# RMSNorm sums of squares added on GpSimd before one matmul by ones, in an eight-core decoder trunk

## The chip, the cores and the metric

One Trainium2 chip; the same program runs on its 8 cores, each with its own prompt and 16 samples. The time is device microseconds of the slowest core; lower is better. A NeuronCore has TensorE (PE, with its weight loads as PEld), VectorE (DVE), ScalarE (ACT), GpSimd (POOL), SyncE (SP) and 16 DMA engines that all queues share.

## The reference

A four-layer trunk of width 1024, for one prompt of 2048 tokens and 16 single-token samples on each core. Every layer has two residual steps, each after an RMSNorm over the 1024 channels:

```python
def rmsnorm(x, g):
    xf = x.astype(jnp.float32)
    y = xf * lax.rsqrt(jnp.mean(xf * xf, axis=-1, keepdims=True) + EPS)
    return (y * g.astype(jnp.float32)).astype(x.dtype)
```

Even layers mix by a projection to four blocks of 512 channels (v, u, x, g): v and u go through chunked spatial gating, `u * (tril(W_s) v + b)` with eight heads of 128x128, x and g through a width-4 causal convolution, a gated linear recurrence (a = exp(...), h = a h + b) and a gelu gate; then an output projection (o) and the residual add. Odd layers mix by trailing means over 2, 4, 8 and 16 tokens, a map per channel group, a scale and the residual add. After each mixer comes the MLP, `square(relu(xn @ w1)) @ w2` with 4096 hidden channels. A final RMSNorm ends it. The states of convolution, recurrence and pooling are also returned.

## The kernel before

**Layout.** The residual stream X stays in SBUF as fp32, channels on partitions: eight chunks c of 128 channels by 2064 columns. Columns are tiles t = 0 to 3 of 512 prompt tokens and t = 4 with the 16 samples. Half g = 0 is t = 0 and 1, half g = 1 is t = 2, 3 and 4.

**Stages.** Stage s = 2l + g runs the mixer of layer l on half g, woven with the MLP of the half before (`mlp_of`). An MLP has 16 units: of each four, two are up-projections (into PSUM, relu by ACT to RT (4 buffers), square by POOL (three of four) or DVE (one of four) to HT), two down-projections (DVE adds PSUM to X). A place of 16 s + i is the start of unit i; units 0, 1, 4, 5, 8, 9, 12 and 13 are up-projections. Stage 0 has no MLP and stage 8 has the MLP alone, with the final norms. An MLP group is eight matmuls into one of four PSUM banks.

**Order of the work.** Each engine's program is a merge (`weave`) of generators that yield a place, a number in units; the order on each engine is fixed by these numbers when the program is built. Mixers get places from `place`, a piecewise linear map from step numbers (POINTS) to units (PACE, for each stage kind and for t even or odd), MLP norms from MLPN, the loads of x from XPL. An engine then runs strictly in its order and waits on semaphores; a place is an order, not a time.

**Norms.** There are 36 norms on 512-column tiles (4 mixer norms and 4 MLP norms for each of four layers, and 4 final ones) and 9 on the samples. In a big one, ACT squares each chunk of X to bf16 into one of four SQ buffers (L803; in layer 0's t = 0 and 1, POOL squares the odd chunks at L1635), PE multiplies by a 128x128 matrix of ones and accumulates the eight chunks in PSUM bank 7 (L492), which sums over the channels and gives the sum to all partitions; ACT takes Ln and Exp (L824, L827), and DVE writes the normed tile (L1142 for an MLP, L1160 and L1373 for mixers). The squares stand at places d c, the matmuls at d c + 2 d, the last at 9 d; d is 0.05 units in MLP norms and 0.1 in others. Square c waits until matmul c - 4 has freed its buffer.

**Weights.** 1 MB blocks (bf16, converted by the DMA from fp32) go through a ring of four buffers; POOL issues these loads (L1579), each waits for the last matmul of the block that held its buffer. The first four have no holder and wait for other things: the first for x of t = 0 (`dX[0]`), the second for both parts of x of t = 2 (`dX[3]`), the third (n == 2) for the landing of the second, the fourth for x of t = 3.

**Start.** SP issues, in order: x of t = 0 (2 MB), the raw spatial-gate matrices (WRAW in VTM), then for each of eight heads one load of its bias row to 64 partitions (BH, L1750) and one of its first matrix element (W0H, L1752), v_norm to all partitions (VNB, L1755), x of t = 1 (waits for x of t = 0), x of t = 2 in two parts (L1717; the second waits for t = 0's transposes), the samples' input and states, and, after t = 1's transposes, x of t = 3 and copies of old states. PE transposes x into X through PSUM (L463). Readers of BH, W0H and VNB wait for the last of the 17 loads, first at L1190.

**Odd mixers.** For each chunk DVE norms (L1373), adds shifted copies (L1388, one to four times), writes the window's mean minus the token to CAT (L1397); PE maps it (L652); POOL carries 15 columns from tile to tile (L1672, L1676).

## Time and profile before

| | us |
|---|---|
| median of 3 runs | 2502.12 |
| lowest and highest run | 2495.92, 2789.39 |
| the profiled execution | 2489.46 |
| span in that execution, slowest core (core 6) | 2487.0 |
| spans of the eight cores | 2463.4 to 2487.0 |
| PE busy, core 6 | 2379.4 (96%) |
| DVE busy | 1266.2 (51%) |
| ACT busy | 888.3 (36%) |
| POOL busy | 745.8 (30%) |

The page shows the slowest core. Times are from the first instruction's start; a group of instructions is named by its line of the kernel, its engine and the tiles that it writes and reads. PE's busy time comes from modelled ends of pipelined matmuls, so the distance from one matmul's start to the next says more than a duration. PEclk is the granted clock as a share of 2.4 GHz.

### The profile page before, as it was taken

Reading aid. Unit: us, or ns where it says so; the run is one execution under the profiler, and the core shown is the slowest. Engines: PE = TensorE matmul, PEld = TensorE weight load, DVE = VectorE, ACT = ScalarE, POOL = GpSimd, SP = SyncE. Lnnn points to the kernel's source line nnn. Section 1 sums busy time; section 2 is a strip of 40 time slices with the busy share of each in tenths; the row PEclk is TensorE's granted clock in tenths of the full one; section 3 lists DMA queues with packets and bytes.
Section 4 is the critical chain, followed back from the end, with each engine's and each line's share of the span. In section 5 each row is a group of like instructions: output and inputs, shape, how many; then the busy total and the mean of one; then the engine's idle time right before and its main releaser. Section 6 shows DMA issues by size and latency. Waiting matters only on the chain.

```text
span 2487.0 us, 40982 instructions; the slowest of 8 cores (2463.4 to 2487.0 us)
## 1 busy us (share of the span) xinstructions
PE 2379.4 (96%) x13426; PEld 1278.7 (51%) x13426; DVE 1266.2 (51%) x1957; ACT 888.3 (36%) x1615; POOL 745.8 (30%) x983
## 2 busy tenths in 40 slices
PE   5698999999999998999999999999999999999997
PEld 3233444446666444455565544445666544456664
DVE  3564555445754764454553554354773568243424
ACT  3553444423324232245244443443322323232222
POOL 2223223223332432243233322322333334133320
PEclk8677999999999998999999999999999999999997
DMA  9664657575444443456676576656544444445531
GB/s 216 94 103 67 96 75 103 85 120 82 71 77 69 69 68 57 69 80 91 90 98 93 78 99 91 92 83 108 77 72 71 69 68 71 68 68 102 103 52 69
DMA packets 200925, 212.23 MB, mean 85 GB/s; under 512 B 7864, under 2 KB 193376, under 8 KB 200692
## 3 DMA queue, kind: packets, MB, share of 16 engines
q0 software_dynamic: 187296, 185.87, 51.8%
q1 hardware_dynamic: 13140, 23.68, 3.2%
q8 instruction: 116, 1.90, 0.3%
q14 instruction: 85, 0.70, 0.1%
q10 hardware_dynamic: 288, 0.09, 0.0%
HBM read 386.56 MB, written 10.89 MB: 160 GB/s over the span
## 4 chain that ended last, share of the span: by engine, by line
PE 88%; DVE 3%; issue 3%; DMA 2%; ACT 2%; SPq 1%; POOL 0%; DVEq 0%; ACTq 0%; POOLq 0%
PE ps L698 69%; PE ps L629 5%; PE ps L492 2%; PE ps L552 2%; PE ps L577 2%; PE ps L529 2%; PE ps L610 2%; DMA ring<-w_in 1%; PE ps L652 1%; PE ps L518 1%; DMA XN<-x_p 1%; DVE TR L1388 1%; SPq L1750 0%; PE ps L594 0%; PE ps L560 0%
## 5 line engine op out<-in xcount | busy, mean ns | idle before, releaser
L698 PE MATMUL ps<-XN,ring 128*128 128x512 bf16 (+2 forms) x5120 | 935.6, 339 | 7.9 <-DVE XN L1142 7.1
L698 PE MATMUL ps<-HT,ring 128*128 128x512 bf16 (+3 forms) x5120 | 929.0, 340 | 2.9 <-POOL HT L1688 2.1
L698 PEld LDWEIGHTS ps<-XN,ring 128*128 128x128 bf16 x5120 | 500.0, 98 | 413.7 <-issue 15.9
L698 PEld LDWEIGHTS ps<-HT,ring 128*128 128x128 bf16 x5120 | 496.9, 98 | 408.8 <-issue 18.1
L1688 POOL TENSOR_TENSOR HT<-RT 128x512 bf16<-128x512 f32 (+2 forms) x480 | 456.5, 955 | 404.0 <-ACT RT L1012 397.7
L1012 ACT ACTIVATE RT<-ps 128x347 f32<-128x347 f32 (+2 forms) x640 | 325.5, 513 | 673.1 <-PE ps L698 644.4
L1461 DVE TENSOR_TENSOR X<-X,ps 128x512 f32<-128x512 f32 (+3 forms) x640 | 368.4, 582 | 282.5 <-PE ps L698 276.8
L1579 POOL DMA_DIRECT2D ring<-ffn_w x128 | 116.2, 908 | 662.2 <-PE ps L698 521.8
L1468 DVE TENSOR_TENSOR HT<-RT 128x512 bf16<-128x512 f32 (+2 forms) x160 | 103.4, 646 | 391.5 <-ACT RT L1012 391.0
L803 ACT ACTIVATE SQ<-X 128x512 bf16<-128x512 f32 x272 | 161.5, 622 | 147.2 <-PE ps L492 108.2
L1388 DVE TENSOR_TENSOR TR<-TR 128x526 f32<-128x526 f32 (+3 forms) x160 | 137.3, 858 | 12.9 <-POOL TR L1672 3.0
L1277 DVE TENSOR_TENSOR X<-X,ps 128x512 f32<-128x512 f32 x64 | 44.0, 688 | 138.4 <-PE ps L629 138.4
L995 ACT ACTIVATE X<-X,DV 128x512 f32<-128x512 f32 x64 | 46.0, 719 | 184.8 <-DVE TR L1373 184.8
L629 PE MATMUL ps<-CAT,ring 128*128 128x512 bf16 x448 | 108.5, 390 | 0.3 <-ACT TR L935 0.3
L492 PE MATMUL ps<-SQ,ONES 128*128 128x512 bf16 x288 | 98.3, 389 | 5.7 <-POOL SQ L1635 2.7
L1142 DVE SCALAR_TENSOR_TENSOR XN<-X,VECT,TR 128x512 bf16<-128x512 f32 (+1 forms) x80 | 75.7, 968 | 0.7 <-ACT TR L827 0.7
L1676 POOL COPY PCAR<-TR 128x15 f32<-128x15 f32 x64 | 24.4, 382 | 165.3 <-DVE TR L1373 163.4
L629 PEld LDWEIGHTS ps<-CAT,ring 128*128 128x128 bf16 x448 | 44.7, 100 | 53.9 <-issue 10.8
L1579 POOL DMA_DIRECT2D ring<-w_in x32 | 29.3, 917 | 133.2 <-PE ps L698 39.7
L552 PE MATMUL ps<-XNT,ring 128*128 128x512 bf16 x224 | 55.9, 395 | 8.7 <-DMA ring<-w_in 8.2
L1160 DVE SCALAR_TENSOR_TENSOR XNT<-X,VECT,RS 128x512 bf16<-128x512 f32 x56 | 48.5, 907 | 30.9 <-ACT RS L827 30.5
L1245 DVE SCALAR_TENSOR_TENSOR TR<-XBUF,VECT,TR 128x512 f32<-128x512 f32 x84 | 63.9, 815 | 0.0
(227 smaller groups left out, 1633.5 us busy)
## 6 DMA issues: line engine op xcount, KB each, us to landing
ring<-ffn_w POOLq DMA_DIRECT2D x128, 1024.0 KB, 9.2
ring<-w_in POOLq DMA_DIRECT2D x32, 1024.0 KB, 10.9
ring<-w_out POOLq DMA_DIRECT2D x16, 1024.0 KB, 8.7
y_p<-XBUF SPq DMA_DIRECT2D x32, 256.0 KB, 2.5
HT<-x_p SPq DMA_DIRECT2D x2, 2048.0 KB, 12.7
XN<-x_p SPq DMA_DIRECT2D x1, 2048.0 KB, 11.7
XNT<-st_pool SPq DMA_DIRECT2D x4, 480.0 KB, 8.8
pool_s<-st_pool SPq DMA_DIRECT2D x2, 896.0 KB, 15.7
```

Of the source, the lines that this page charges most:

```text
L492: handle.matmul(ps[:, :], ONES[:], SQ[:, c % 4, :], start=(c == 0), stop=(c == 7)).then_inc(*mNorm.up((kind, l, t, c)))
L552: mm = handle.matmul(ps[:, :], W[:, k, j * 128:(j + 1) * 128], xnt(l, t)[:, k, :], start=(k == 0), stop=(k == 7))
L629: mm = handle.matmul(ps[:, :], W[:, k, mi * 128:(mi + 1) * 128], cat(l, t)[:, k, :], start=(k == 0), stop=(k == 7))
L698: mm = handle.matmul(PS[b][:, 0:N], W[:, k, mi * 128:(mi + 1) * 128], rhs, start=(k == 0), stop=(k == 7))
L803: f(SQ[:, c % 4, :], X[:, c, c0:c0 + N], AF.Square).then_inc(*aSq.up((kind, l, t, c)))
L1012: f(RT[n % 4][:, 0:N], PS[bank_of[("mlp", 0, key)]][:, 0:N], AF.Relu).then_inc(*aRelu.up(key))
L1142: stt(XN[:, c, c0:c0 + N], X[:, c, x0:x0 + N], VECT[:, gain:gain + 1], rsf(l, 3 * g)[:, c0:c0 + N], op0=ALU.mult, op1=ALU.mult).then_inc(* ...
L1388: tt(nxt[:, off + sh:527], cur[:, off + sh:527], cur[:, off:527 - sh], ALU.add).then_inc(*vWin.up((l, t, c, step)))
L1461: tt(X[:, m, c0:c0 + N], X[:, m, c0:c0 + N], PS[bank_of[("mlp", 1, key)]][:, 0:N], ALU.add).then_inc(*vY.up(key))
L1468: tt(HT[:, m, col:col + N], r, r, ALU.mult).then_inc(*vH.up(key))
L1579: handle.dma_start(out=RING[i][:], in_=src).then_inc(*dRing[i].up(key))
L1688: handle.tensor_tensor(HT[:, m, col:col + N], r, r, ALU.mult).then_inc(*kH.up(key))
```

## The change

Thirty of the 36 big norms are summed in another way (`summed`; left out are mixer and MLP norms of layer 0's t = 0 and 1, and final norms of t = 2 and 3). ACT squares chunk 0 into a new fp32 tile ACC and chunks 1 to 7 into two fp32 tiles SQF, which lie over the four bf16 SQ buffers. POOL adds each square into ACC (seven adds of 128x512, the last one written as bf16 to SQ), each waiting for the square and for the add before it. PE then does one matmul by ones, at the place of the former eighth one, after the last add. Square c waits for add c - 2; the first squares of such a norm wait for the matmul of the norm before.

The vectors of the spatial gate are loaded in 11 loads, not 17: VNB, then for each half of the partitions one load of BH for four heads and four of W0H; in layer 0 these stand behind x of t = 1 and 2 in SP's order. The first ring loads wait for other things: the second for x of t = 1, the third for x of t = 2. The transposes of t = 1, 2 and 3 have new places (1.4, 2.5, 2.5), and PACE and MLPN have new numbers.

```diff
--- before.py
+++ after.py
@@ -41,30 +41,30 @@
 
 POINTS = (0, 1.1, 2.05, 3.05, 4.05, 5, 6.05, 7.05, 8)
 PACE = {
-    (0, 0): [0, 1.1, 2.05, 3.05, 3.65, 5, 5.95, 8.6, 9.2],
-    (0, 1): [2.8, 4.5, 6.2, 6.95, 8.0, 8.8, 10.1, 11.8, 12.45],
-    (1, 0): [0.0, 0.4, 1.2, 1.6, 1.65, 4.65, 5.6, 5.7, 6.95],
-    (1, 1): [2.05, 5.75, 6.7, 7.4, 7.45, 8.75, 11.45, 12.35, 13.3],
-    (2, 0): [0, 0.3, 1.2, 1.45, 1.5, 3.25, 4.4, 5.4, 6.35],
+    (0, 0): [0, 1.1, 2.05, 3.05, 3.45, 5.4, 5.95, 8.65, 9.2],
+    (0, 1): [2.8, 4.5, 6.0, 7.25, 8.0, 8.6, 9.9, 11.6, 12.45],
+    (1, 0): [0.0, 0.75, 1.3, 1.6, 1.65, 4.5, 5.6, 5.7, 6.95],
+    (1, 1): [2.05, 5.75, 6.7, 7.4, 7.45, 8.75, 11.45, 12.3, 13.35],
+    (2, 0): [0, 0.9, 1.25, 1.45, 1.5, 3.25, 4.4, 5.4, 6.35],
     (2, 1): [5.3, 5.9, 7.15, 7.85, 7.95, 10.7, 12.6, 13.2, 14.15],
-    (3, 0): [0, 0.35, 2.1, 2.3, 2.5, 4.2, 5.9, 6.1, 7.05],
-    (3, 1): [5.3, 7.4, 7.95, 8.95, 9.0, 10.75, 12.55, 12.95, 13.9],
-    (4, 0): [0.2, 1.25, 2.65, 4.95, 5.85, 6.0, 7.05, 8.05, 9.0],
-    (4, 1): [4.6, 5.7, 7.45, 9.25, 10.25, 11.2, 12.25, 13.25, 14.2],
-    (5, 0): [0, 1.1, 2.0, 3.85, 5.25, 5.8, 6.85, 7.85, 8.8],
-    (5, 1): [5.1, 6.2, 7.65, 9.15, 10.25, 11.2, 12.25, 13.25, 14.2],
+    (3, 0): [0, 1.35, 2.1, 2.3, 2.5, 4.2, 5.9, 6.1, 7.05],
+    (3, 1): [5.3, 7.4, 7.95, 8.95, 9.0, 10.75, 12.55, 12.95, 13.5],
+    (4, 0): [0.05, 1.35, 2.85, 4.8, 5.8, 5.95, 7.0, 8.0, 8.9],
+    (4, 1): [4.45, 6.0, 7.6, 8.95, 10.3, 11.25, 12.3, 13.3, 14.45],
+    (5, 0): [0.05, 1.75, 2.95, 4.8, 6.35, 6.7, 7.75, 8.75, 9.7],
+    (5, 1): [3.7, 5.65, 7.5, 9.1, 10.25, 11.2, 12.3, 13.3, 14.25],
 }
 
 MLPN = {
-    0: [11.75, 12.25, 14.25, 13.05],
-    1: [12.6, 13.1, 14.6, 14.55],
-    2: [12.95, 14.5, 15.2, 15.1],
-    3: [13.1, 13.9, 14.7, 14.5],
-    4: [12.8, 13.6, 14.3, 14.2],
-    5: [10.8, 13.05, 14.05, 13.95],
+    0: [11.6, 12.1, 14.15, 13.05],
+    1: [12.3, 12.9, 14.4, 14.3],
+    2: [13.1, 14.5, 15.2, 15.1],
+    3: [13.1, 14.25, 14.8, 14.65],
+    4: [11.35, 14.55, 15.25, 15.15],
+    5: [10.7, 13.05, 13.3, 14.0],
 }
 
-XPL = [-9, 1.6, 1.7, 2.5]
+XPL = [-9, 1.4, 2.5, 2.5]
 DC0, DHC0, DHBA0, DHBX0, DPBS0 = 0, 8, 16, 24, 32
 
 
@@ -146,6 +146,7 @@
         XBR = sb("XBUF", [128, 4 * 516], F32)
         TR = sb("TR", [128, 4096], F32)
         SQ = sb("SQ", [128, 4, 512], BF16)
+        ACC = sb("ACC", [128, 512], F32)
         XCB = [sb(f"XCB{i}", [128, 512], BF16) for i in range(2)]
         RS = sb("RS", [128, 512], F32)
         IDENT = sb("IDENT", [128, 128], F32)
@@ -185,6 +186,7 @@
         XNT = XNTR[:, :].rearrange("p (c n) -> p c n", c=8)
         T1 = [HTR[:, 1024 * i:1024 * (i + 1)].bitcast(F32) for i in range(8)]
         XCB1 = [RT[i][:, 0:256].bitcast(BF16) for i in range(2)]
+        SQF = [SQ[:, 2 * i:2 * i + 2, :].rearrange("p a b -> p (a b)").bitcast(F32) for i in range(2)]
         XNT1 = XNR[:, 0:4096].rearrange("p (c n) -> p c n", c=8)
         CAT1 = XNR[:, 4096:8192].rearrange("p (c n) -> p c n", c=8)
         SPT = [XNTR[:, 2048 * h:2048 * (h + 1)].bitcast(F32) for h in range(2)]
@@ -206,8 +208,8 @@
         EPS1 = CONSTS[:, 0:1]
 
 
-        kConst, kMask, kWbd, kZero, kPow, kXcar, kHcar, kPin, kPcar, kH, kSq = [sem(n) for n in (
-            "kConst", "kMask", "kWbd", "kZero", "kPow", "kXcar", "kHcar", "kPin", "kPcar", "kH", "kSq")]
+        kConst, kMask, kWbd, kZero, kPow, kXcar, kHcar, kPin, kPcar, kH, kSq, kAcc = [sem(n) for n in (
+            "kConst", "kMask", "kWbd", "kZero", "kPow", "kXcar", "kHcar", "kPin", "kPcar", "kH", "kSq", "kAcc")]
         mTr, mNorm, mV, mU, mS, mX, mGate, mG, mO, mPool, mSel, mH, mY = [sem(n) for n in (
             "mTr", "mNorm", "mV", "mU", "mS", "mX", "mGate", "mG", "mO", "mPool", "mSel", "mH", "mY")]
         aVec, aCopy, aSq, aRs, aV, aVs, aU, aXb, aXcb, aGate, aDecay, aG, aBias, aRelu = [sem(n) for n in (
@@ -371,16 +373,25 @@
             for c in range(8):
                 x_ready(eng, kind, l, t, c)
 
+        def summed(kind, l, t):
+
+            return t < 4 and not (l == 0 and t < 2) and not (kind == "fin" and t >= 2)
+
         def sq_free(eng, kind, l, t, c):
 
-            if c >= 4:
-                eng.wait_ge(mNorm, (kind, l, t, c - 4))
-                return
             n = norms.index((kind, l, t)) - 1
             while n >= 0 and norms[n][2] == 4:
                 n -= 1
-            if n >= 0:
-                eng.wait_ge(mNorm, (*norms[n], c + 4))
+            before = norms[n] if n >= 0 else None
+            if summed(kind, l, t):
+                if c >= 3:
+                    eng.wait_ge(kAcc, (kind, l, t, c - 2))
+                elif before and (c or summed(*before)):
+                    eng.wait_ge(mNorm, (*before, 7))
+            elif c >= 4:
+                eng.wait_ge(mNorm, (kind, l, t, c - 4))
+            elif before:
+                eng.wait_ge(mNorm, (*before, 7 if summed(*before) else c + 4))
 
         def place_of_x(t, c):
 
@@ -482,6 +493,13 @@
                     for c in range(8):
                         mm = handle.matmul(ps[:, 0:16], ONES[:], S_SQ[:, c, :], start=(c == 0), stop=(c == 7))
                     mm.then_inc(*mNorm.up((kind, l, t, 0)))
+                    return
+                if summed(kind, l, t):
+                    yield norm_place(kind, l, t, 9 * d)
+                    ps = bank("norm", (kind, l, t), aRs, (kind, l, t, 0))
+                    pe.wait_ge(kAcc, (kind, l, t, 7))
+                    handle.matmul(ps[:, :], ONES[:], SQ[:, 0, :], start=True, stop=True).then_inc(
+                        *mNorm.up((kind, l, t, 7)))
                     return
                 for c in range(8):
                     yield norm_place(kind, l, t, d * c + 2 * d)
@@ -800,7 +818,10 @@
                         yield norm_place(kind, l, t, d * c)
                         x_ready(act, kind, l, t, c)
                         sq_free(act, kind, l, t, c)
-                        f(SQ[:, c % 4, :], X[:, c, c0:c0 + N], AF.Square).then_inc(*aSq.up((kind, l, t, c)))
+                        out = SQ[:, c % 4, :]
+                        if summed(kind, l, t):
+                            out = SQF[c % 2] if c else ACC[:, :]
+                        f(out, X[:, c, c0:c0 + N], AF.Square).then_inc(*aSq.up((kind, l, t, c)))
                     yield norm_place(kind, l, t, 10 * d + 0.03)
                 last = 0 if t == 4 else 7
                 act.wait_ge(mNorm, (kind, l, t, last))
@@ -1570,11 +1591,11 @@
                     elif n == 0:
                         pool.wait_ge(dX[0], 0)
                     elif n == 1:
+                        pool.wait_ge(dX[1], 1)
+                    elif n == 2:
                         pool.wait_ge(dX[3], 1)
                     elif n == 3:
                         pool.wait_ge(dX[1], 3)
-                    elif n == 2:
-                        pool.wait_ge(dRing[slot_of[("u", 0, 0)]], ("u", 0, 0))
                     i = slot_of[key]
                     handle.dma_start(out=RING[i][:], in_=src).then_inc(*dRing[i].up(key))
 
@@ -1633,6 +1654,15 @@
                         sq_free(pool, kind, 0, t, c)
                         x = X[:, c, t * 512:(t + 1) * 512]
                         handle.tensor_tensor(SQ[:, c % 4, :], x, x, ALU.mult).then_inc(*kSq.up((kind, 0, t, c)))
+
+            def sums(kind, l, t):
+                for c in range(1, 8):
+                    yield norm_place(kind, l, t, norm_step(kind) * (c + 0.5))
+                    pool.wait_ge(aSq, (kind, l, t, c))
+                    if c > 1:
+                        pool.wait_ge(kAcc, (kind, l, t, c - 1))
+                    handle.tensor_tensor(ACC[:, :] if c < 7 else SQ[:, 0, :], ACC[:, :], SQF[c % 2],
+                                         ALU.add).then_inc(*kAcc.up((kind, l, t, c)))
 
             def carry(l, t, b, j):
                 yield place(l, t, lru_at(l, t, j, "copy"))
@@ -1688,6 +1718,7 @@
                     handle.tensor_tensor(HT[:, m, col:col + N], r, r, ALU.mult).then_inc(*kH.up(key))
 
             parts = [constants(), rings(), prepare(0, 1.1), prepare(2, 16 * 3 + 10)]
+            parts += [sums(*key) for key in norms if summed(*key)]
             parts += [squares(kind, t) for kind in ("mix", "mlp") for t in range(2)]
             for s in range(9):
                 l, g = mix_of(s)
@@ -1745,14 +1776,18 @@
                 handle.dma_start(out=WRAW[:], in_=I["sgu_w"][e_].rearrange("h t s -> t h s")).then_inc(*dWr.up(l))
                 if l:
                     sp.wait_ge(vSmp, (l - 2, "a", 1))
-                for h in range(8):
-                    q0 = (h % 2) * 64
-                    handle.dma_start(out=BH[q0:q0 + 64, h // 2, :],
-                                     in_=I["sgu_b"][e_, h, :].partition_broadcast(64)).then_inc(*dSgu.up((l, 2 * h)))
-                    handle.dma_start(out=W0H[q0:q0 + 64, h // 2:h // 2 + 1],
-                                     in_=I["sgu_w"][e_, h, 0:1, 0:1].rearrange("a b -> (a b)").partition_broadcast(
-                                         64)).then_inc(*dSgu.up((l, 2 * h + 1)))
-                handle.dma_start(out=VNB[:], in_=I["v_norm"][e_].partition_broadcast(128)).then_inc(*dSgu.up((l, 16)))
+                else:
+                    yield -11.2
+                handle.dma_start(out=VNB[:], in_=I["v_norm"][e_].partition_broadcast(128)).then_inc(*dSgu.up((l, 0)))
+                for h in range(2):
+                    handle.dma_start(out=BH[h * 64:h * 64 + 64, :, :],
+                                     in_=I["sgu_b"][e_, h::2, :].partition_broadcast(64)).then_inc(
+                        *dSgu.up((l, 1 + h)))
+                    for j in range(4):
+                        handle.dma_start(out=W0H[h * 64:h * 64 + 64, j:j + 1],
+                                         in_=I["sgu_w"][e_, 2 * j + h, 0:1, 0:1].rearrange("a b -> (a b)")
+                                         .partition_broadcast(64)).then_inc(
+                            *dSgu.up((l, 16) if h and j == 3 else (l, 3 + 4 * h + j)))
                 if l == 0:
                     return
                 yield at + 0.9
```

## Rows read from the trace of the kernel before

**Rows 1.** The page: PE and the other engines' busy time; the chain by engine.

```profile
PE 2379.4 (96%) x13426; PEld 1278.7 (51%) x13426; DVE 1266.2 (51%) x1957; ACT 888.3 (36%) x1615; POOL 745.8 (30%) x983
PE 88%; DVE 3%; issue 3%; DMA 2%; ACT 2%; SPq 1%; POOL 0%; DVEq 0%; ACTq 0%; POOLq 0%
```

**Rows 2.** Windows: stretch, length, busy by engine (count), granted clock, DMA share, GB/s.

```profile
0.00:240.00 240.00, 175.34 (x740) 79.03 (x741) 122.12 (x184) 106.08 (x177) 65.11 (x113) 0.77 0.68 120
240.00:2440.00 2200.00, 2172.93 (x12508) 1180.81 (x12507) 1123.18 (x1736) 767.25 (x1410) 680.66 (x871) 0.99 0.55 81
```

**Rows 3.** The page's costliest groups: matmuls by ones, squares on ScalarE.

```profile
L803 ACT ACTIVATE SQ<-X 128x512 bf16<-128x512 f32 x272 | 161.5, 622 | 147.2 <-PE ps L492 108.2
L492 PE MATMUL ps<-SQ,ONES 128*128 128x512 bf16 x288 | 98.3, 389 | 5.7 <-POOL SQ L1635 2.7
```

**Rows 4.** PE in order of time in stage 1: start, duration, what.

```profile
500.77 0.81 PE L492 MATMUL ps<-SQ,ONES 128*128 128x512 bf16 x3
501.42 1.89 PE L698 MATMUL ps<-XN,ring 128*128 128x512 bf16 x8
```

**Rows 5.** GpSimd's groups by shape: busy us, mean ns of one, idle before.

```profile
L1688 POOL TENSOR_TENSOR HT<-RT 128x512 bf16<-128x512 f32 x192 | 212.6, 1111 | 207.5 <-ACT RT L1012 205.3 <-DVE TR L1388 1.2
```

**Rows 6.** GpSimd at the start, two instructions that wait on each other.

```profile
15.66 0.19 POOL L1552 TENSOR_SCALAR_AFFINE_SELECT SEL<-SEL 120x8 f32<-120x8 f32 x1
15.98 0.19 POOL L1556 TENSOR_SCALAR_AFFINE_SELECT SEL<-SEL 120x8 f32<-120x8 f32 x1
```

**Rows 7.** One MLP norm inside unit 13 of stage 3: ACT, POOL, PE.

```profile
1014.68 1.14 ACT L803 ACTIVATE SQ<-X 128x512 bf16<-128x512 f32 x2
...
1016.66 1.03 POOL L1688 TENSOR_TENSOR HT<-RT 128x512 bf16<-128x512 f32 x1 [1.15 <-ACT RT L1012]
...
1020.75 1.04 POOL L1688 TENSOR_TENSOR HT<-RT 128x512 bf16<-128x512 f32 x1 [0.66 <-ACT RT L1012]
...
1024.01 0.38 PE L492 MATMUL ps<-SQ,ONES 128*128 128x512 bf16 x1
```

**Rows 8.** SyncE's queue at the start: the first vector load and the next x.

```profile
2.12 5.87 SPq L1750 DMA_DIRECT2D BH<-sgu_b  x1
...
19.71 0.59 SPq L1722 DMA_DIRECT2D HT<-x_p  x1
```

**Rows 9.** PE at the start in order of time: transposes of x, v, u.

```profile
12.96 2.82 PE L463 MATMUL ps<-IDENT,XN 128*128 128x128 f32 x12
...
35.16 5.49 PE L463 MATMUL ps<-IDENT,HT 128*128 128x128 f32 x32 [4.60 <-DMA HT<-x_p]
42.29 0.41 PE L463 MATMUL ps<-IDENT,CAT 128*128 128x128 f32 x2 [1.64 <-DMA XN<-x_p]
...
46.64 7.77 PE L529 MATMUL ps<-ring,XNT 128*128 128x512 bf16 x32
54.23 1.23 PE L463 MATMUL ps<-IDENT,HT 128*128 128x128 f32 x8
...
69.06 3.57 PE L552 MATMUL ps<-XNT,ring 128*128 128x512 bf16 x8 [8.15 <-DMA ring<-w_in]
```

**Rows 10.** The chain of waits at the start: the second ring load.

```profile
42.58 26.23 DMA ring<-w_in
```

**Rows 11.** The window sums of odd mixers by line: min/median/max ns.

```profile
L1388 DVE TENSOR_TENSOR TR<-TR x160: 685/704/1632, 578.2 to 2108.4; 128x526 f32<-128x526 f32 x64, 128x524 f32<-128x524 f32 x48, 128x520 f32<-128x520 f32 x32, 128x512 f32<-128x512 f32 x16
```

**Rows 12.** All engines in order of time at the end of stage 3's mixer.

```profile
942.94 1.58 POOL L1688 TENSOR_TENSOR HT<-RT 128x512 bf16<-128x512 f32 x1 [0.69 <-ACT RT L1012]
943.72 1.34 DVE L1388 TENSOR_TENSOR TR<-TR 128x512 f32<-128x512 f32 x1
...
946.48 2.17 DVE L1397 SCALAR_TENSOR_TENSOR CAT<-TR 128x512 bf16<-128x512 f32 x1
...
948.80 0.81 PE L652 MATMUL ps<-CAT,XBUF 128*128 128x512 bf16 x3 [3.08 <-DVE CAT L1397]
```

**Rows 13.** The window behind it, columns as in rows 2.

```profile
944.00:992.00 48.00, 40.23 (x192) 20.49 (x191) 17.60 (x33) 8.51 (x17) 7.35 (x11) 0.82 0.36 52
```

## The prediction

> **What bounds the kernel now.** I read the page first, then windows, then the order of time at three places. The page shows PE busy for 2379 of 2487 us and the chain by engine 88% on PE; no other engine is over 51% [rows 1]. The windows say where PE is the bound: from 240 to 2440 us it is busy 2173 of 2200 us at a clock of 0.99, while in the first 240 us it is busy for only 175 at a clock of 0.77 [rows 2]. So there are two kernels in one. In the long part each matmul taken away is time, and each wait put in front of PE is time lost. In the start, waits and transfers set the time. POOL is busy for 681 of those 2200 us: room on average, which says nothing of a chain at one place.
>
> **Part 1: matmuls that go.** 30 norms lose seven of eight matmuls by ones, 210 in all. The group's mean of 389 ns is a latency, and even its 98.3 us over 288 is not the price [rows 3]. The distance of starts is: three of them lie between 500.77 and 501.42, 0.217 us each [rows 4], at full clock. All thirty are in the long part, where the granted clock is 0.99. 210 x 0.217 = **45.6 us off**, if PE stays without gaps. ACT's 622 ns squares keep their number and shape of input; I cost their fp32 output at nothing, since ACT is a third busy there, and without that cover it would be some part of 240 x 0.6 us.
>
> **Part 2: adds that come.** 210 adds of 128x512 in fp32 on POOL. The trace has no such add; the nearest row is POOL's square of the same shape, also a two-operand TENSOR_TENSOR, 1.03 to 1.04 us undisturbed [rows 7] and 1.11 us in the mean [rows 5]. Two dependent instructions on POOL stand 0.32 us apart where one takes 0.19, so a hop is 0.13 us [rows 6]. POOL gets 210 x 1.11 = 233 us more, 914 of 2150: no bound as a sum. The chain of one norm is two squares (1.14 for the pair [rows 7]) and seven adds with their hops, 7 x 1.17 = 8.2: **9.3 us** from first square to sum, when POOL does nothing else. Before, ACT's eight squares alone were 5 us.
>
> What window does it have? The matmul stands at the place where the eighth was. In the norm shown, 9.3 us lie between the first square's start, 1014.68, and the eighth matmul's, 1024.01 [rows 7]; without the seven matmuls ahead it is 9.3 - 7 x 0.217 = 7.8 us. POOL also has three MLP squares between (1016.66 and 1020.75 are the first and the last), 3.1 us. So it needs 12.4 in 7.8 us: PE would wait **4.6 us**. Behind PE's matmul in its queue is the MLP itself; behind ACT's square that waits for an add stand the relus, and behind POOL's add the squares of the MLP and the ring loads, which have a whole unit to spare.
>
> How many norms are so tight? This one comes back in stage 7, MLPN keeps its place (13.05, an up-projection). Most others are not: the mixer norms have d = 0.1, a window twice as long; MLPN moves the norms of stages 2 and 6 from 12.8 and 13.6 to 11.35 and 14.55, the second of stage 5 from 13.9 to 14.25, all into down-projections, where POOL squares nothing and ACT has no relus, so that squares can run ahead of their place; PACE stretches the first steps of mixers, (2, 0) from 0.3 to 0.9 units. I bound the waits from below by 0 and from above by 4.6 us at each of five MLP norms in up-projections (13.05 twice, 13.1 twice, 12.9 once) and 23 us in all. I take **8 us**, nearer to the lower end: two tight ones nearly whole.
>
> **Part 3: POOL beside DVE.** The window sums take 704 ns in the median and up to 1632 [rows 11]. The order of time shows why: at 943.72 one takes 1.34 us while POOL's square, started at 942.94, takes 1.58, and the next window result takes 2.17 us; PE then waits 3.08 us for it [rows 12], and the following 48 us run at a clock of 0.82, against 0.99 in the stretch around [rows 13, 2]. Each adds to the other where both read two operands from SBUF. Four mixer norms (the second tile of stages 2, 3, 6 and 7) now put seven adds beside windows: 28 adds, each worth up to 0.6 us on DVE (1.34 - 0.70), 17 us in all. DVE is not PE: below 0 (the windows have the slack of their place), above 17. I take **2 us**. The Trainium skill, GPSIMD Engine Reference, section Performance versus the Vector engine, has a POOL add of 2048 fp32 columns at 4497 ns; by an estimate from that, a quarter is 1.12 us, and the chain would be 9.9 us in place of 9.3; the trace's mean square, 1.11, agrees. Its section Specifications says that POOL's SBUF interface is shared with VectorE instructions of two SBUF inputs; the 1.34 us row agrees.
>
> **Part 4: the start.** Seventeen vector loads keep SP from 2.12 until x of t = 1 goes out at 19.71 [rows 8], though x of t = 0 was in at 12.96 [rows 9]. Now t = 1 goes at about 13.0, and would be in 6.7 us earlier, 28.5 in place of 35.2 [rows 9], by the same duration. The second ring load (u weights) hangs on that, not on t = 2: 28.5 in place of 42.58, and with its 26.2 us [rows 10] it is in at 54.7, not 68.8. On PE: t = 1's transposes at about 30.6 after the masks, 5.5 us, then v (7.8) at once, since t = 2 now comes after it, then t = 2 (4.4, from 42.29 to 46.64) and t = 3 (5.8 us), a microsecond of small ones: 56, and u can begin there, at 69.06 before [rows 9]. That is 13 us. The third ring load goes at t = 2's landing and not at the second's; its weights are wanted at 70. The moved vectors are 11 issues of 0.6 us in a queue that is past its x loads; their first reader is behind v, over 10 us later. Bounds: 0, if the transfers of the first 60 us are limited by bytes and all only change order; 20, if the clock of 0.77 in that stretch also rises because PE waits less. I take **12 us off**, close to the path's own sum. The 6 loads fewer in layer 2 are hidden by a whole stage: nothing.
>
> **Sum.** 2489.5 - 45.6 + 8 + 2 - 12 = 2441.9 us for an execution like the profiled one. The median shown is 0.51% above it (2502.12 over 2489.46), so 2441.9 x 1.0051 = **2454 us**, 1.9% less. About 2% is what a measurement of this kernel can tell from no change, and the forecast lies just inside it.
>
> **Rivals.**
> A, **the waits don't come and the start gives more**: the places were given to fit POOL's chain, ACT runs ahead in down-projections, and a stall like the one of 3.08 us goes. 2489.5 - 45.6 - 20 = 2423.9, x 1.0051 = 2436; with the 0.18 x 48 = 8.6 us of clock loss behind such a stall also back [rows 13], 2428. For it: only two windows are tight on paper. Against: part 2's 12.4 in 7.8 us. It is all faster by over 2%; from 10 us more than my sum's gain there are many mixtures, and part of my forecast's own spread lies there too.
> B, **the start gives nothing** because bytes limit it: 2453.9, x 1.0051 = 2466. Speaks for it the DMA share of 0.68 over 240 us [rows 2], against it that same number. Within 2%.
> C, **windows and adds hold each other**: 17 us for DVE in place of 2, and one more stall with its clock loss (3.1 + 8.6) in each of stages 3 and 7: 2441.9 + 15 + 23 = 2480, 2493. Within 2%.
> D, **slower**: the wait at the one matmul takes the place of the seven. Its place is PE's queue at each norm that is not in a down-projection, 22 of 30; its price 4.6 us as in the tight norm; it decides from (45.6 + 12)/22 = 2.6 us each. 2489.5 - 57.6 + 22 x 4.6 = 2533, x 1.0051 = 2546, 1.8% slower, and over 2% once a clock loss of rows 13 follows one of them. Against it: most windows are 13 us and longer.
> E, **it doesn't do what it says**: PE's 96% is modelled, and the freed time might come back as gaps. The 27 us of gaps in 2200 [rows 2] speak against; it would be within 2%.
>
> **How the numbers follow.** Forecast 0.42 (2452 to 2466 and its edges), A 0.37, B 0.06, C 0.05, D 0.08, E 0.02. Faster by over 2%: A and 0.05 of the forecast, 0.42. Slower by over 2%: half of D, and a part that nothing here names, 0.06. Within: 0.52. The range goes from A's lower end, 2428, to just short of C, 2488; left out are D, most of C and a gain beyond A.
>
> **What would show it.** Right: 78 matmuls by ones of 512 columns in place of 288; PE's busy time in the long part down by some 45 us; POOL up by 220 to 240; u's first matmul at 53 to 60; "PE waits for POOL" at the norm's line, under 10 us in all and mostly in stages 3 and 7. Wrong: adds of over 1.3 us in the mean, PE waiting for POOL by 20 us or more, u still after 65, or stretches with a clock under 0.9 after 240 us that were not there.

## The result: slower by 1.2%

The changed kernel takes 2531.65 us (median of 6 runs, 2525.45 to 2856.89), 1.0121 times the kernel before, 95% interval 1.0076 to 1.0167. The forecast was 1.9% faster, 2454 us, with a range of 2428 to 2488. Some executions of both kernels are longer because one half of the chip is granted a lower clock; the ratios leave them out, so they are not the ratio of the medians. The changed kernel ran beside executions of the kernel before at 2495.9 and 2502.1 us; in the later comparisons the kernel before has a median of 2481.8 to 2482.5 us. One per cent is 25 us. The changed kernel was not run again beside the later ones, so a difference between its ratio and one of theirs carries at least the 0.0045 of its interval, 11 us either way.

The profiled execution took 2525.84 us with a span of 2524.1 (2489.46 and 2487.0 before). The page of the changed kernel: busy time by engine, the chain by engine, and four of the costliest groups (columns as in the groups ahead of the prediction).

```profile
PE 2375.4 (94%) x13216; PEld 1271.3 (50%) x13216; DVE 1323.1 (52%) x1957; ACT 893.2 (35%) x1615; POOL 1026.2 (41%) x1193
...
PE 81%; DVE 7%; issue 4%; DMA 3%; ACT 2%; POOL 2%; ACTq 0%; DVEq 0%; POOLq 0%; SPq 0%
...
L716 PE MATMUL ps<-HT,ring 128*128 128x512 bf16 (+3 forms) x5120 | 934.3, 342 | 7.6 <-POOL HT L1718 5.8
...
L1489 DVE TENSOR_TENSOR HT<-RT 128x512 bf16<-128x512 f32 (+2 forms) x160 | 146.8, 917 | 385.7 <-ACT RT L1033 385.2
...
L1664 POOL TENSOR_TENSOR ACC<-ACC,SQ 128x512 f32<-128x512 f32 x180 | 238.4, 1325 | 42.4 <-ACT SQ L824 32.0
...
L824 ACT ACTIVATE SQ<-X 128x512 f32<-128x512 f32 (+1 forms) x242 | 148.6, 625 | 168.6 <-POOL ACC L1664 124.9
```

Against [rows 1], 210 matmuls are gone, 210 instructions are new on POOL, and PE's share of the chain fell from 88% to 81%; VectorE and POOL took most of it. The MLP square that VectorE does (L1489) now takes 917 ns in the mean, 646 before; the change doesn't touch this instruction, only what stands around it. POOL's adds take 1325 ns in the mean, against the 1.11 us of the forecast.

The next view is the windows over the long part, on the profiled core (columns as in [rows 2]):

```profile
240.00:2440.00 2200.00, 2137.45 (x12072) 1151.99 (x12071) 1169.67 (x1718) 759.28 (x1387) 938.21 (x1062) 0.97 0.55 81
```

Busy PE went from 2173 [rows 2] to 2137 us and the granted clock from 0.99 to 0.97 (on core 3, from 240 to 2400 us, from 1.00 to 0.98): gaps and clock are where the time went. PE's gaps can be read one by one. I took core 3, which lies in the half of the chip with the shorter spans in both executions (median of its four cores 2469.2 us before and 2492.7 after, of the other four 2481.7 and 2512.6), from the first MLP matmul of stage 1 to the last of the kernel: 2233.3 us before, 2258.5 after. Two things were summed over it (from 30 us in). "Gaps" is the distance between the starts of two matmuls less the time that the first one's columns take at the granted clock, wherever that is over 0.3 us. "Clock" is the length of each stretch times what its granted clock lacks of 1. The kernels named in the table are the experiments below.

| kernel | long part, core 3 | gaps | clock | change of gaps + clock | less 45.6 | change measured |
|---|---|---|---|---|---|---|
| before | 2233.3 | 29.4 | 10.2 | | | |
| after | 2258.5 | 78.3 | 34.1 | +72.8 | +27.2 | +25.2 |
| e4_tiny | 2201.1 | 40.5 | 13.7 | +14.6 | -31.0 | -32.2 |
| e8_tinyodd | 2230.8 | 60.2 | 20.5 | +41.1 | -4.5 | -2.5 |
| e9_tinymlp | 2245.0 | 69.7 | 29.0 | +59.1 | +13.5 | +11.7 |
| e7_dve | 2212.5 | 49.3 | 15.4 | +25.1 | -20.5 | -20.8 |
| e5_loose | 2268.2 | 49.9 | 27.3 | +37.6 | (no matmul gone) | +34.9 |
| e6_memset | 2231.3 | 32.1 | 6.8 | -0.7 | (no matmul gone) | -2.0 |

For all kernels that lack the 210 matmuls, 45.6 us off and the gaps and clock on give the measured change within 2 us (within 3 where no matmul is gone). So the matmuls were worth what part 1 said. The table is bookkeeping: it shows where the time went and not why, and what made 73 us of gaps and lost clock is left to the experiments.

### The profile page after: what moved, and what is told of

It is laid out like the page before. It is cut to its first block, busy times and chain, and to the rows that moved or that the text cites. A ratio compares the mean times of both kernels' runs of the same rounds, so it can differ in the third digit from the quotient of the medians.

```text
span 2524.1 us, 40958 instructions; the slowest of 8 cores (2489.3 to 2524.1 us)
## 1 busy us (share of the span) xinstructions
PE 2375.4 (94%) x13216; PEld 1271.3 (50%) x13216; DVE 1323.1 (52%) x1957; ACT 893.2 (35%) x1615; POOL 1026.2 (41%) x1193
## 4 chain that ended last, share of the span: by engine, by line
PE 81%; DVE 7%; issue 4%; DMA 3%; ACT 2%; POOL 2%; ACTq 0%; DVEq 0%; POOLq 0%; SPq 0%
PE ps L716 64%; PE ps L647 4%; PE ps L570 2%; PE ps L595 2%; PE ps L628 2%; DMA ring<-w_in 2%; DVE TR L1409 2%; PE ps L547 2%; DVE HT L1489 1%; POOL ACC L1664 1%; PE ps L670 1%; PE ps L536 1%; PE ps L612 1%; DVE TR L1507 0%; PE ps L510 0%
## 5 line engine op out<-in xcount | busy, mean ns | idle before, releaser
L716 PE MATMUL ps<-XN,ring 128*128 128x512 bf16 (+2 forms) x5120 | 957.0, 347 | 11.7 <-DVE XN L1163 8.4
L716 PEld LDWEIGHTS ps<-XN,ring 128*128 128x128 bf16 x5120 | 509.2, 100 | 437.0 <-issue 76.3
L1489 DVE TENSOR_TENSOR HT<-RT 128x512 bf16<-128x512 f32 (+2 forms) x160 | 146.8, 917 | 385.7 <-ACT RT L1033 385.2
L1664 POOL TENSOR_TENSOR ACC<-ACC,SQ 128x512 f32<-128x512 f32 x180 | 238.4, 1325 | 42.4 <-ACT SQ L824 32.0
L824 ACT ACTIVATE SQ<-X 128x512 f32<-128x512 f32 (+1 forms) x242 | 148.6, 625 | 168.6 <-POOL ACC L1664 124.9
L1409 DVE TENSOR_TENSOR TR<-TR 128x526 f32<-128x526 f32 (+3 forms) x160 | 147.1, 919 | 16.1 <-POOL TR L1702 6.8
L1706 POOL COPY PCAR<-TR 128x15 f32<-128x15 f32 x64 | 27.3, 427 | 173.3 <-DVE TR L1394 171.7
L1600 POOL DMA_DIRECT2D ring<-w_in x32 | 29.4, 918 | 111.0 <-PE ps L716 39.3
L1394 DVE SCALAR_TENSOR_TENSOR TR<-X,VECT,RS 128x512 f32<-128x512 f32 x64 | 54.5, 852 | 11.2 <-ACT RS L848 11.2
## 6 DMA issues: line engine op xcount, KB each, us to landing
ring<-w_in POOLq DMA_DIRECT2D x32, 1024.0 KB, 10.2
HT<-x_p SPq DMA_DIRECT2D x2, 2048.0 KB, 13.7
```

The costliest lines, as they stand in the source:

```text
L716: mm = handle.matmul(PS[b][:, 0:N], W[:, k, mi * 128:(mi + 1) * 128], rhs, start=(k == 0), stop=(k == 7))
L824: f(out, X[:, c, c0:c0 + N], AF.Square).then_inc(*aSq.up((kind, l, t, c)))
L1409: tt(nxt[:, off + sh:527], cur[:, off + sh:527], cur[:, off:527 - sh], ALU.add).then_inc(*vWin.up((l, t, c, step)))
L1489: tt(HT[:, m, col:col + N], r, r, ALU.mult).then_inc(*vH.up(key))
L1600: handle.dma_start(out=RING[i][:], in_=src).then_inc(*dRing[i].up(key))
L1664: handle.tensor_tensor(ACC[:, :] if c < 7 else SQ[:, 0, :], ACC[:, :], SQF[c % 2], ALU.add).then_inc(*kAcc.up((kind, l, t, c)))
```

## What holds the long part: VectorE behind GpSimd

The same core 3 in order of time, a norm of an odd layer's mixer in stage 2, beside an MLP up-projection (start, duration, engine, line; in brackets the idle time before and its releaser):

```profile
548.35 1.25 POOL L1664 TENSOR_TENSOR ACC<-ACC,SQ 128x512 f32<-128x512 f32 x1
...
549.56 8.93 DVE L1489 TENSOR_TENSOR HT<-RT 128x347 bf16<-128x347 f32 x1 [3.74 <-ACT RT L1033]
549.57 0.75 POOL L1718 TENSOR_TENSOR HT<-RT 128x347 bf16<-128x347 f32 x1
...
550.29 1.26 POOL L1664 TENSOR_TENSOR ACC<-ACC,SQ 128x512 f32<-128x512 f32 x1
551.52 0.75 POOL L1718 TENSOR_TENSOR HT<-RT 128x347 bf16<-128x347 f32 x1
...
556.13 1.25 POOL L1664 TENSOR_TENSOR SQ<-ACC,SQ 128x512 bf16<-128x512 f32 x1
557.35 0.75 POOL L1718 TENSOR_TENSOR HT<-RT 128x346 bf16<-128x346 f32 x1
...
557.53 0.38 PE L501 MATMUL ps<-SQ,ONES 128*128 128x512 bf16 x1 [0.46 <-POOL SQ L1664]
558.06 0.94 POOL L1600 DMA_DIRECT2D ring<-ffn_w  x1
558.58 1.51 ACT L1033 ACTIVATE RT<-ps 128x346 f32<-128x346 f32 x4 [4.02 <-DVE HT L1489]
559.14 0.52 DVE L1489 TENSOR_TENSOR HT<-RT 128x346 bf16<-128x346 f32 x1 [0.66 <-ACT RT L1033]
...
559.18 2.08 PE L716 MATMUL ps<-XN,ring 128*128 128x347 bf16 x13 [1.28 <-ACT RT L1033]
```

POOL alternates an add of 1.25 and an MLP square of 0.75 us with no time between. VectorE's square of 347 columns begins at 549.56 and ends at 558.49 (the next one, of 346 columns, takes 0.52 us at 559.14). By then POOL's last square (557.35 + 0.75 = 558.10) is through and POOL issues a transfer. The square got in nowhere among nine POOL instructions, of which the view shows five. Behind it ACT's relus stood for 4.02 us. PE waited 0.46 us at the matmul that I had my eye on, and then 1.28 us for the relus.

Seventy microseconds later, at the next such norm of the stage, the same thing costs far more. The same core:

```profile
621.40 5.69 DVE L1489 TENSOR_TENSOR HT<-RT 128x346 bf16<-128x346 f32 x1
...
625.46 1.25 POOL L1664 TENSOR_TENSOR ACC<-ACC,SQ 128x512 f32<-128x512 f32 x1
627.01 2.67 DVE L1409 TENSOR_TENSOR TR<-TR 128x524 f32<-128x524 f32 x3
...
632.10 0.62 DVE L1426 TENSOR_TENSOR CAT<-TMP,TR 128x15 bf16<-128x15 f32 x1
...
632.87 1.44 PE L670 MATMUL ps<-CAT,XBUF 128*128 128x512 bf16 x3 [7.98 <-DVE CAT L1426]
```

The square ends at 627.09, 0.38 us after POOL's add (625.46 + 1.25 = 626.71). The window sums are queued behind it and came late, and PE stood 8 us for their result. The windows of this stretch, and of the same work in a run whose adds are 16 columns wide in the mixer norms of odd layers (e8_tinyodd, below); first after, then e8_tinyodd:

```profile
564.00:620.00 56.00, 55.76 (x373) 36.15 (x371) 45.60 (x77) 15.11 (x30) 26.06 (x35) 1.00 0.46 67
620.00:640.00 20.00, 11.05 (x56) 6.27 (x57) 14.75 (x14) 5.94 (x14) 12.01 (x12) 0.74 0.35 52
```

```profile
564.00:620.00 56.00, 56.00 (x377) 36.72 (x376) 40.34 (x74) 17.25 (x34) 23.62 (x37) 1.00 0.49 76
620.00:640.00 20.00, 17.26 (x103) 10.45 (x102) 15.62 (x20) 8.62 (x18) 13.15 (x19) 0.91 0.34 53
```

The clock falls to 0.74 in the stretch in which PE stood, from 1.00 before it (of the two levels 2.4 and 1.2 GHz, about half the stretch at the lower); with the narrow adds it is 0.91. The stall of 3.08 us with 0.82 behind it in [rows 12, 13] has the same order of events in small.

Between 240 and 2400 us core 3 has one VectorE instruction of 3.1 us or longer in the kernel before (3.47, which every kernel of the table has too) and seven after: 8.93, 5.69, 4.01, 3.10, 3.47, 8.93 and 4.02. The other cores have four to seven. These long holds are the extreme and not the whole price: e5_loose below loses 29 us and has none of them but the 3.47.

The Trainium skill, SBUF — State Buffer, sections SBUF: two separate sides and Who interferes with whom, has VectorE and GpSimd share one pair of SBUF ports and calls it an exclusive lock: a VectorE instruction with two SBUF inputs and a GpSimd instruction that reads SBUF exclude each other for a whole instruction, and one that only writes is no rival. The trace agrees on who excludes whom (e6_memset below), and shows a wait of nine instructions and not of one.

## The experiments

Ratios are to the kernel before, with the 95% interval, each from runs on one chip side by side. Of each edit the lines that carry it are shown, without those between them.

**e1_start: the new start alone.** The kernel before with the eleven loads for layer 0 and the places of stage 0:

```diff
-    0: [11.75, 12.25, 14.25, 13.05],
+    0: [11.6, 12.1, 14.15, 13.05],
-XPL = [-9, 1.6, 1.7, 2.5]
+XPL = [-9, 1.4, 2.5, 2.5]
+                        pool.wait_ge(dX[1], 1)
-                for h in range(8):
+                for h in range(2):
```

> The kernel before with the new start alone: fewer vector loads behind x of t = 1 and 2, the new waits of the first ring loads, the new transposes' places, and the numbers of PACE (0, 0), (0, 1) and MLPN 0. No sums. If the start gave what the changed kernel's cores 3, 4, 6 and 7 show at the MLP's first matmul (10 to 13 us early), the ratio to the kernel before is 0.995 to 0.998. If cores 1, 2 and 5 (0 to 6 us late) are the rule, it is 1.00. Whoever puts the loss on the start expects over 1.005.

Measured 0.9994 (0.9983 to 1.0004): nothing. SyncE's queue on core 3, and the transposes of x of t = 3 on PE, say why this core gains nothing:

```profile
12.25 0.37 SPq L1722 DMA_DIRECT2D HT<-x_p  x1
...
19.79 0.55 SPq L1750 DMA_DIRECT2D VNB<-v_norm  x1
...
21.17 2.72 SPq L1756 DMA_DIRECT2D W0H<-sgu_w  x4
...
25.00 10.07 SPq L1756 DMA_DIRECT2D W0H<-sgu_w  x4
35.11 1.66 SPq L1727 DMA_DIRECT2D TR<-x_s  x1
...
43.59 0.38 SPq L1722 DMA_DIRECT2D HT<-x_p  x1
...
64.04 5.69 PE L463 MATMUL ps<-IDENT,HT 128*128 128x128 f32 x32 [8.32 <-DMA HT<-x_p]
```

x of t = 1 goes out at 12.25, as forecast. But x of t = 3 is behind the eleven moved loads, the last four of which take 2.5 us each to issue and not 0.6; it goes at 43.59, PE stands 8.32 us for it ahead of its transposes, and u begins at 70.7 on this core (68.6 before). Over the eight cores u's first matmul is at 59.5 to 70.7 us, against 61.7 to 71.9 before; some cores gain, and three lose 2 to 3 us.

**e3_oldplaces: sums at the old places.** The changed kernel with PACE and MLPN of stages 1 to 8 as before:

```diff
-    (2, 0): [0, 0.9, 1.25, 1.45, 1.5, 3.25, 4.4, 5.4, 6.35],
+    (2, 0): [0, 0.3, 1.2, 1.45, 1.5, 3.25, 4.4, 5.4, 6.35],
-    4: [11.35, 14.55, 15.25, 15.15],
+    4: [12.8, 13.6, 14.3, 14.2],
```

> The changed kernel with the places of before in stages 1 to 8 (PACE and MLPN but for stage 0). If the new places make the gaps of PE, above all the 8 and 5 us at the window matmuls of stages 2 and 6, this is faster than the changed kernel by 15 us or more, ratio to before 1.005 or less. If the adds' length makes them, old places only give the chains less room: ratio 1.01 to 1.03, with more waits at the matmul by ones, as stage 3's and 7's 4.6 us of the prediction.

Measured 1.0518 (1.0425 to 1.0611). The norm matmul's row by line on core 3, what ended the idle time ahead of it:

```profile
L501 PE MATMUL ps<-SQ,ONES x30: 376/583/631, 212.6 to 2415.5; 128*128 128x512 bf16 x30
its engine sat idle before it (us, times) until:
  issue: 94.8, 23
  POOL SQ L1664: 86.2, 22
```

The loss is larger than I expected (1.01 to 1.03). 22 of 30 norms wait for POOL, 3.9 us each: the mechanism of my rival D, nearly at its price. That its count comes out too is chance, since D counted the norms at the new places. In the changed kernel the same line has 13.6 us in 11 (core 3). So the new places are what makes the sums bearable.

**e4_tiny: six of seven adds 16 columns wide.** Every place, wait and instruction of the changed kernel stays:

```diff
+                    w = 16 if c < 7 else 512
```

> The changed kernel, but six of the seven adds of each sum are 16 columns wide (the last one is whole), so that the sums leave out most of the squares; every wait and place stays. If the loss is in the adds' length and in what they do to VectorE beside them, PE's gaps of 78 us (core 3) fall back to about 35 and the clock loss of 34 to about 12, and the full 45.6 us come: ratio 0.975 to 0.985. If the new places or the new waits as such are the cause, the gaps stay and the ratio is 1.00 to 1.01.

Measured 0.9859 (0.9841 to 0.9877), median 2447.25, a little above the range that I gave for the adds' length. By the difference to 1.0121, the width of 180 adds is 0.0262 x 2482 = 65 us, give or take 12; the long part of core 3 gives 2258.5 - 2201.1 = 57. The width makes both the delay of VectorE and the length of the chain: on core 3 PE's 13.6 us of waits for POOL at the matmul by ones are gone as well. An add that narrow still takes 0.27 us on POOL, so this is what the change would be worth if its adds were nearly free: 35 us off, most of part 1's 45.6.

**e5_loose: adds that nobody waits for.** e1_start with 210 adds at the places of the sums, on a tile that nothing else reads; all eight matmuls stay:

```diff
+                    handle.tensor_tensor(LB[:, :], LB[:, :], LB[:, :], ALU.add).then_inc(*kAcc.up((kind, l, t, c)))
```

> The kernel of the new start alone, with 210 adds of 128x512 in fp32 on GpSimd at the places of the sums, on a tile of their own that nobody reads; the eight matmuls by ones stay. If adds cost by holding up VectorE and GpSimd's other work (two engines at one port), the time rises by 10 us or more over that kernel, adds take over 1.2 us in the mean, and window results and MLP squares get longer. If they cost only by PE's wait for the sum, it is within 5 us of that kernel.

Measured 1.0112 (1.0094 to 1.0130), 0.0118 above e1_start: 29 us for instructions on which nothing depends. The mean of its adds is 1.11 us, under the 1.2 that I expected. By line on core 3, its adds (minimum, median and maximum in ns):

```profile
L1645 POOL TENSOR_TENSOR LB<-LB x210: 1027/1038/1948, 199.4 to 2342.7; 128x512 f32<-128x512 f32 x105
```

And VectorE's square among the groups of its page:

```profile
L1469 DVE TENSOR_TENSOR HT<-RT 128x512 bf16<-128x512 f32 (+2 forms) x160 | 132.0, 825 | 374.6 <-ACT RT L1013 369.9
```

There is no hold of 3.5 us or more in this kernel. The price is many small ones: on core 3, 38 of VectorE's 160 squares take over 1 us, against 10 in e1_start; the changed kernel has 38 too, but six of over 2.5 us where these two have one.

An add that reads one tile twice takes 1.04 us, like the MLP square that reads its input twice [rows 5, 7]. The real one reads two tiles; by line on the profiled core of the changed kernel:

```profile
L1664 POOL TENSOR_TENSOR ACC<-ACC,SQ x180: 1249/1270/2180, 202.8 to 2357.0; 128x512 f32<-128x512 f32 x180
L1664 POOL TENSOR_TENSOR SQ<-ACC,SQ x30: 1254/1266/1717, 224.2 to 2358.4; 128x512 bf16<-128x512 f32 x30
```

The forecast's price for an add, taken from the square, was that of the wrong operands.

**e6_memset: the same time on GpSimd, without reading.** e5_loose, with a memset as long in place of the add:

```diff
-                    handle.tensor_tensor(LB[:, :], LB[:, :], LB[:, :], ALU.add).then_inc(*kAcc.up((kind, l, t, c)))
+                    handle.memset(LB[:, :].bitcast(BF16), 0.0).then_inc(*kAcc.up((kind, l, t, c)))
```

> The kernel of the 210 loose adds, with each add made a memset of the same tile (1024 bf16 columns, about 0.95 us, no operand read). Loose adds cost 28 us (ratio 1.0112). If they cost by reading two operands beside VectorE, memsets cost under 8 us and the ratio is 0.998 to 1.003. If they cost by keeping GpSimd from its MLP squares and ring loads, it is about the same as with adds, 1.008 to 1.012.

Measured 1.0008 (0.9980 to 1.0037). The page's groups, VectorE's square and the memset:

```profile
L1469 DVE TENSOR_TENSOR HT<-RT 128x512 bf16<-128x512 f32 (+2 forms) x160 | 105.6, 660 | 388.7 <-ACT RT L1013 384.0
...
L1645 POOL MEMSET LB<- 128x1024 bf16 x210 | 200.2, 953 | 10.5
```

200 us more on POOL (232 in e5_loose) cost nothing that can be measured; the interval leaves room for 9 us at most. So it is not POOL's time that costs, nor what is queued behind it. What sets the two kernels apart is that the adds read SBUF while VectorE does. VectorE's square stays at 660 ns here (646 before) and goes to 825 beside the adds.

**e7_dve: the sums on VectorE.** The changed kernel, sums moved to VectorE's program at the same places:

```diff
-                    pool.wait_ge(aSq, (kind, l, t, c))
+                    dve.wait_ge(aSq, (kind, l, t, c))
-                    handle.tensor_tensor(ACC[:, :] if c < 7 else SQ[:, 0, :], ACC[:, :], SQF[c % 2],
+                    tt(ACC[:, :] if c < 7 else SQ[:, 0, :], ACC[:, :], SQF[c % 2],
```

> The changed kernel with the seven adds of each sum moved from GpSimd to VectorE, at the same places. VectorE's own two-operand instruction of that shape takes 0.70 us, so the chain is 6 us in place of 9. If length of chain and the two engines' meeting are the loss, most of it goes: ratio 0.985 to 0.995. If VectorE beside the windows is the scarce one, 147 us more there make it worse than the changed kernel: over 1.012, with gaps of 5 us and more at the window matmuls.

Measured 0.9904 (0.9886 to 0.9922), median 2457.39. VectorE's groups on core 3:

```profile
L1497 DVE TENSOR_TENSOR ACC<-ACC,SQ 128x512 f32<-128x512 f32 x180 | 138.1, 767 | 48.6 <-ACT SQ L824 44.4 <-issue 0.2
L1497 DVE TENSOR_TENSOR SQ<-ACC,SQ 128x512 bf16<-128x512 f32 x30 | 23.4, 782 | 6.1 <-ACT SQ L824 5.2 <-DVE ACC L1497 0.2
```

The busier engine is the better place: an add takes 0.77 us there, so the chain is shorter, and both contenders are in one queue; this run doesn't tell the two apart. VectorE goes from 51% to 58% of the span, and no instruction of it is over 3.5 us.

**e8_tinyodd and e9_tinymlp: which norms.** Narrow adds in the 8 mixer norms of odd layers, and in the 14 MLP norms:

```diff
+                    w = 16 if c < 7 and kind == "mix" and l % 2 else 512
```

```diff
+                    w = 16 if c < 7 and kind == "mlp" else 512
```

> The changed kernel with the first six adds 16 columns wide in the eight mixer norms of odd layers alone; those sums leave out most of the squares. If the loss sits where sums meet window results (stages 2, 3, 6 and 7), half or more of the 65 us between tiny and full adds comes back: ratio 1.000 or less. If it is spread by number, 8/30 of it, 17 us: 1.005.

> The changed kernel with the first six adds 16 columns wide in the 14 MLP norms alone; those sums leave out most of the squares. Spread by number it is 14/30 of 65 us, 30 us: ratio 1.000. If the MLP norms stand well in down-projections and the mixer norms carry the loss, under 12 us comes back: 1.008 or more.

Measured 0.9973 (0.9962 to 0.9984) and 1.0047 (1.0031 to 1.0062): of the 65 us, 0.0148 x 2482 = 37 are the 8 odd mixers' and 0.0074 x 2482 = 18 the 14 MLP norms', 4.6 us a norm and 1.3. Each of the two carries the 11 us of the changed kernel's interval; the long part of core 3 gives 27.7 and 13.5, so 3.5 us a norm and 1.0, and the order is the same. VectorE's square by line on core 3, first in e8_tinyodd, then in e9_tinymlp (minimum, median, maximum in ns):

```profile
L1489 DVE TENSOR_TENSOR HT<-RT x160: 491/668/3104, 219.4 to 2400.1; 128x512 bf16<-128x512 f32 x64, 128x347 bf16<-128x347 f32 x64, 128x346 bf16<-128x346 f32 x32
```

```profile
L1489 DVE TENSOR_TENSOR HT<-RT x160: 490/668/8926, 221.9 to 2416.7; 128x512 bf16<-128x512 f32 x64, 128x347 bf16<-128x347 f32 x64, 128x346 bf16<-128x346 f32 x32
```

The instruction of 8.9 us goes when the odd mixers' adds are narrow and stays when the MLP's are. The medians are equal, so what sets these two apart is in a few long instructions.

**e12_looseodd: contention at those norms alone.** e5_loose with the adds of the 8 odd mixers' norms only (56).

```diff
+                      if k[2] < 4 and k[0] == "mix" and k[1] % 2]
```

> The kernel of the new start alone, with the 56 loose adds that stand at the mixer norms of odd layers, out of the 210 that cost 28 us together. If the cost is made where GpSimd's adds meet the window results, these cost 15 us or more: ratio 1.005 and over. If it is spread by number, 56/210 of 28, 7.5 us: 1.002 to 1.003.

Measured 1.0046 (1.0028 to 1.0064), between the two ratios that I had expected, and 0.0052 above e1_start: 13 us, where the real sums at the same norms cost 28 to 37. The loose adds are 0.2 us shorter and wait for nothing, and they stand at the old places; no VectorE instruction beside them goes over 3.5 us. What makes POOL's row gapless in the real ones (the longer add, the squares that arrive in pairs with it, or the new places) wasn't told apart.

**e10_actvec: the eleven loads in ScalarE's queue.** e1_start, the loads issued behind ScalarE's own vector loads:

```diff
+                gate_vectors(handle, 0)
-                if l:
-                    sp.wait_ge(vSmp, (l - 2, "a", 1))
-                else:
-                    yield -11.2
+                sp.wait_ge(vSmp, (l - 2, "a", 1))
+                gate_vectors(handle, l)
```

> The kernel of the new start alone, with layer 0's eleven spatial-gate loads issued by ScalarE's queue behind its own ten, not by SyncE between x of t = 2 and x of t = 3. In the start alone SyncE's queue was held by them (four of the one-element loads took 10 us to issue beside the x transfers), so x of t = 3 went out at 43.6 us, later than before. If that ate the start's gain, x of t = 3 goes out at about 38, u's first matmul comes by 60 to 64 on every core and the time falls by 4 to 10 us: 0.996 to 0.998. If bytes or the recurrence of tile 0 set the start, the ratio stays at 0.999 to 1.000.

Measured 0.9971 (0.9958 to 0.9984), median 2472.41. Core 3, ScalarE's queue:

```profile
8.40 3.37 ACTq L436 DMA_DIRECT2D W0H<-sgu_w  x4
11.80 0.63 ACTq L433 DMA_DIRECT2D BH<-sgu_b  x1
12.46 2.98 ACTq L436 DMA_DIRECT2D W0H<-sgu_w  x4
15.75 1.28 ACT L783 ACT_TABLE_LOAD   x1 [15.75 <-DVE VECT L1079]
```

The eight issues take 6.4 us here and 12.8 in SyncE's queue later. On this core PE's first transposes are 1.6 us later for it (15.15 and 13.54), but u's first matmul is at 59.9 to 65.0 us on the eight cores, and the slowest core sets the time. The Trainium skill, DMA: Bandwidth & Descriptors, section Issuing engines are not separate DMA queues, says that a second issuing engine saves only the time of the issue, usually small beside the transfer; here the issues were on the path, and the saving is 0.2 to 0.3% of the kernel.

**e11_both: e7_dve with those loads.**

```diff
+                gate_vectors(handle, 0)
```

> The sums on VectorE (ratio 0.9904 by itself) together with the spatial-gate loads on ScalarE's queue. If the two parts add, 0.987 to 0.989; if the start is worth nothing whatever the queue, 0.990 to 0.991.

Measured 0.9862 (0.9846 to 0.9878), median 2446.81: faster than both kernels. e10_actvec is 0.0023 below e1_start, and 0.9904 less that would be 0.988; within the intervals the two gains add. It keeps what the change meant to bring, 210 matmuls fewer and the earlier start.

## Why the prediction was wrong, step by step

- **Part 1, 45.6 us off: held.** The table closes with it within 2 us for the five kernels that lack the matmuls.
- **Part 2, the adds: the price was too low, and the wait right by luck.** "The nearest row is POOL's square of the same shape" was nearest in shape and not in operands: 1.27 us and not 1.04 to 1.11. The 1.12 us of the estimate from the Trainium skill (GPSIMD Engine Reference, section Performance versus the Vector engine) is below what the trace shows as well. The waits for POOL at the one matmul, on which I spent most of the step, are 9.4 us in 7 on the profiled core (13.6 in 11 on core 3), where I took 8 from two tight norms of nearly 4.6. No wait is over 2.9 us; they are spread over many norms. ScalarE's squares waited 124.9 us for the adds, which I had at nothing; how much of that reached PE was not measured.
- **Part 3, 2 us for POOL beside VectorE: the step that failed most.** The order of time had shown me the mechanism [rows 12], with its stall and its clock loss [rows 13]. I then priced it per pair, 28 adds x 0.6, bounded it at 17, and took 2 because "DVE is not PE". Three things were wrong in that. I counted only window sums, and not VectorE's MLP squares, which stand beside the norms and ahead of ACT's relus. I counted four of the eight odd mixers' norms. And I let one add delay one instruction, where a POOL that is behind can hold VectorE for its whole row. Measured: 29 us for adds that only stand there (at the old places), where the term has 2. For the real ones, gaps and lost clock grew by 72.8 us on core 3, where parts 2 and 3 together have 10; the width of the adds is 57 of them, waits included.
- **Part 4, 12 us off at the start: failed, it is worth nothing.** u's first matmul is at 60.4 to 72.4 us on the eight cores of the changed kernel, 61.7 to 71.9 before, where I had 56. That is rival B, and one thing more. The second ring load went out early, and landed when it always had. The chain of waits of the changed kernel on its profiled core, against 42.58 and 26.23 in [rows 10]:

```profile
26.68 42.04 DMA ring<-w_in
68.97 3.57 PE ps L570 x8
```

  42.58 + 26.23 = 68.8 before, 26.68 + 42.04 = 68.7 now, and the DMA share of the stretch from 30 to 70 us is 1.05 on this core (0.91 before). The forecast used the old duration for a transfer that now shares the engines with what is already under way. "11 issues of 0.6 us in a queue that is past its x loads" was wrong twice: up to 2.5 us each, and x of t = 3 is behind them. Which of the two holds a core differs from core to core; e10_actvec takes the second away and has 0.3%.
- **The rivals.** What came is C's mechanism, windows and adds that hold each other, plus B. I gave them 0.05 and 0.06, and had no rival in which both come. C's price was 38 us over the forecast's 10 for waits and contention; measured it is 63 over them. D's mechanism is large only at the old places (e3_oldplaces). I gave 0.52 to a time within 2%, and there it is, but the only rival that was slower than the kernel before was D, at 0.08: the sum had one large term with a sure sign, and costs that I had bounded by single instructions.
- **The signs named ahead.** Of those that would show it wrong, adds of over 1.3 us in the mean (1.325), u after 65 us (69.0 on the profiled core) and new stretches with a clock under 0.9 (0.74) came; PE's waits for POOL stayed under 20. Of those that would show it right, the 210 matmuls went; POOL grew by 280 us (745.8 to 1026.2) and not by 220 to 240.

Not tried: the eight matmuls at the new places. So the places' own share in the 11 us of gaps that e4_tiny still has over the kernel before is open.

## What to carry to other kernels

Before an elementwise instruction with SBUF inputs is put on GpSimd, list what VectorE reads from SBUF in the same stretch and who waits for it: the price is VectorE's delay, and it can run through GpSimd's whole row of instructions, not one pair. GpSimd's idle share says nothing of that (30% busy before; 200 us of memsets cost nothing measurable, 210 adds 29 us). When a transfer is started earlier, give it a longer duration unless the DMA share at its new time leaves room, and count the issue time of each small load in the queue that it goes to.
